# Attention weight-value products as two 64-column halves over 128 key rows, one accumulator bank a unit

## The diff under test

`av(n)` takes all 128 key rows in one matmul for each head: two matmuls, each 128 rows by 64 columns, write partitions 0 to 63 and 64 to 127 of one bank. The bank is 4 for even units and 5 for odd ones. VectorE copies that one bank out at the end of a unit, and adds nothing. The batch's weight-value products come after both score foursomes; before, they stood between them. Unit 31's last small products, done after the loop, all use bank 4.

```diff
@@ def av(n)
+            b = 4 + u % 2
             if kt == 0:
-                take(4)
-                take(5)
-            for rr_ in range(2):
-                for hh in range(2):
-                    hd = 2 * p + hh
-                    ins = h.matmul(PS[hh * 64:(hh + 1) * 64, (4 + rr_) * 512:(5 + rr_) * 512],
-                                   lhsT=V[rr_ * 64:(rr_ + 1) * 64, kt, hd * 64:hd * 64 + 64],
-                                   rhs=PT(n)[rr_ * 64:(rr_ + 1) * 64, hh * 512:(hh + 1) * 512],
-                                   start=kt == 0, stop=kt == NKT - 1)
+                take(b)
+            for hh in range(2):
+                hd = 2 * p + hh
+                ins = h.matmul(PS[hh * 64:(hh + 1) * 64, b * 512:(b + 1) * 512], lhsT=V[:, kt, hd * 64:hd * 64 + 64],
+                               rhs=PT(n)[:, hh * 512:(hh + 1) * 512], start=kt == 0, stop=kt == NKT - 1)
             ins.then_inc(s["av"], 1)
             if kt == NKT - 1:
-                leave(4, (s["avc"], u + 1))
-                leave(5, (s["ave"], u + 1))
+                leave(b, (s["ave"], u + 1))
@@ tensor, the loop over the batches
             if 2 * b + 2 < NSTEP:
                 qk(2 * b + 2)
+            if 2 * b + 3 < NSTEP:
+                qk(2 * b + 3)
             for n in av_steps(b):
                 av(n)
-            if 2 * b + 3 < NSTEP:
-                qk(2 * b + 3)
             for kind, i, part, nparts, bk in SLOTS[b]:
                 fill(kind, i, part, nparts, bk)
@@ tensor and vector, behind the loop
-            (den, turn, spread)[j](31, (4, 5, 4)[j])
+            (den, turn, spread)[j](31, 4)
@@ vector, read_values(u)
             w.wait_ge(s["av"], NKT * u + NKT)
-            copy(xs, bank(4)).then_inc(s["avc"], 1)
-            w.wait_ge(s["avc"], u + 1)
-            tt(xs, xs, bank(5), ALU.add).then_inc(s["ave"], 1)
+            copy(xs, bank(4 + u % 2)).then_inc(s["ave"], 1)
```

More of the change, by code:

```diff
@@ L38 @@
  kln krs qra qrs fps fe fs ff ch che gx gxe pq pqe pp ppd px pxd ar arh ard
- qk exp av add avc ave den rp turn rT spr attn m0 m1 m2 m3 t0 t2 d1 d3 mt
+ qk exp av add ave den rp turn rT spr attn m0 m1 m2 m3 t0 t2 d1 d3 mt
  po eg x1 pg pu sg act pd dg dx drs fin
@@ L1227, in vector @@
             if j < 3:
-                (reciprocals, turned, scale)[j](31, (4, 5, 4)[j])
+                (reciprocals, turned, scale)[j](31, 4)
             if j == 2:
```

## The program it belongs to

```python
def one_block(q_blk):       # q (B, 128, 4 kv, 4 group, 64), k and v (B, 2304, 4, 64)
    s = jnp.einsum('bqkgd,btkd->bkgqt', q_blk, k).astype(jnp.float32) * scale
    p = jax.nn.softmax(s, axis=-1).astype(v.dtype)
    return jnp.einsum('bkgqt,btkd->bqkgd', p, v)      # the weight-value products
...
merged = g_attn * (attn @ w_attn_proj) + g_four * (fourier_mix(four) @ w_fourier_proj)
x = x + gt_m * (merged @ w_o)
x = x + gt_f * swiglu(modulate(rms_norm(x, g_norm_ffn[layer]), sh_f, sc_f), w_gate_up[layer], w_down[layer])
```

## Baseline

| | |
|---|---|
| time before, median of 3 runs | 1462.21 us (1460.8 to 1622.99) |
| profiled execution | 1458.17 us, its slowest core's span 1456.6 us |
| busy in the span: PE, DVE, ACT | 1283.7 us (88%), 839.2 us (58%), 819.0 us (56%) |
| attention stage, 147.2 to 868 us (720.8 us): PE, DVE, ACT busy | 637.84, 563.90, 616.72 us |
| granted clock, 147.2 to 400 us and 400 to 868 us | 0.92, 0.99 |
| exp, 128x1024 | 576 of 1040 ns |
| score matmuls, weight-value matmuls, 64x64x512 each | 2304 and 2304, mean 403 and 386 ns |
| TensorE's idle time before scores that an exp ended | 15.8 us, 27 times |
| ScalarE's idle time before exps that scores ended | 64.1 us, 84 times |

### One profiled run, no edit

How to read it: one execution, slowest core, us unless ns; L and a number is a source line. 1 busy time by engine, 2 the same in 40 slices (tenths; PEclk the granted TensorE clock), 3 DMA queues, 4 the chain that set the end, 5 groups by cost and what they waited for, 6 DMA issues and landing times.

```text
span 1456.6 us, 28382 instructions; the slowest of 8 cores (1447.3 to 1456.6 us)
## 1 busy us (share of the span) xinstructions
PE 1283.7 (88%) x10096; PEld 570.4 (39%) x10096; DVE 839.2 (58%) x1270; ACT 819.0 (56%) x1053; POOL 143.4 (10%) x187
## 2 busy tenths in 40 slices
PE   2466988878789888989999998999999999999997
PEld 1453333333233333333333333454444444444443
DVE  1476777886678777888777773584121121223443
ACT  5254987877789887988899981374111111111101
POOL 1000211211021221110000000120000000000000
PEclk9978999998999999999999999999999999999999
DMA  9942331310221211322243439664345331113331
GB/s 211 249 84 59 59 67 30 60 59 9 52 43 36 51 29 35 69 52 47 46 72 69 72 72 206 128 181 166 66 80 87 59 73 30 29 58 116 116 116 58
DMA packets 24224, 116.50 MB, mean 80 GB/s; under 512 B 3581, under 2 KB 3734, under 8 KB 19990
## 3 DMA queue, kind: packets, MB, share of 16 engines
q0 software_dynamic: 9072, 65.54, 25.5%
q1 hardware_dynamic: 15014, 49.14, 10.2%
HBM read 163.42 MB, written 16.78 MB: 124 GB/s over the span
## 4 chain that ended last, share of the span: by engine, by line
PE 65%; DVE 10%; DMA 9%; issue 8%; ACT 6%; POOL 2%; DVEq 0%; SPq 0%; ACTq 0%; POOLq 0%
PE PS L417 39%; PE PS L775 10%; PE PS L497 8%; DVE SB L944 6%; PE PS L513 5%; ACT SB L903 4%; DMA x_scratch<-SB 3%; DMA SB<-w_kv 3%; DMA SB<-w_mix 2%; POOL SB L1286 1%; DVE SB L955 1%; DMA SB<-x 1%; DVE SB L952 1%; DVE SB L1011 1%; PE PS L619 1%
## 5 line engine op out<-in xcount | busy, mean ns | idle before, releaser
L417 PE MATMUL PS<-SB 128*128 128x512 bf16 (+1 forms) x3328 | 760.7, 378 | 54.1 <-DVE SB L944 12.7
L903 ACT ACTIVATE SB<-PS 128x1024 bf16<-128x1024 f32 x576 | 559.8, 1040 | 72.8 <-PE PS L497 64.1
L944 DVE TENSOR_TENSOR SB<-SB 128x2048 bf16<-128x2048 bf16 (+8 forms) x531 | 464.7, 886 | 62.1 <-POOL SB L1286 8.8
L417 PEld LDWEIGHTS PS<-SB 128*128 128x128 bf16 x3328 | 307.2, 99 | 454.6 <-issue 165.0
L944 DVE TENSOR_TENSOR SB<-PS,SB 128x512 f32<-128x512 f32 (+3 forms) x262 | 172.1, 674 | 333.4 <-PE PS L417 246.9
L497 PE MATMUL PS<-SB 64*64 64x512 bf16 x2304 | 238.7, 403 | 19.6 <-ACT SB L903 15.8
L934 ACT ACTIVATE SB<-PS 128x512 f32<-128x512 f32 x88 | 52.4, 597 | 241.2 <-PE PS L417 237.2
L513 PE MATMUL PS<-SB 64*64 64x512 bf16 x2304 | 173.7, 386 | 14.1 <-DVE SB L944 13.6
L775 PE MATMUL PS<-SB 128*128 128x512 bf16 x704 | 152.1, 379 | 1.0 <-DVE SB L944 1.0
L497 PEld LDWEIGHTS PS<-SB 64*64 64x64 bf16 x2304 | 72.1, 106 | 152.1 <-issue 128.2
L775 PEld LDWEIGHTS PS<-SB 128*128 128x128 bf16 x704 | 68.7, 98 | 84.4 <-issue 1.5
(11 more groups left out here) (68 smaller groups left out, 405.5 us busy)
## 6 DMA issues: line engine op xcount, KB each, us to landing
SB<-w_mix POOLq DMA_DIRECT2D x32, 896.0 KB, 9.0
SB<-x SPq DMA_DIRECT2D x32, 512.0 KB, 10.4
SB<-w_ada POOLq DMA_DIRECT2D x12, 1024.0 KB, 10.4
SB<-w_gu POOLq DMA_DIRECT2D x11, 1024.0 KB, 9.7
x_scratch<-SB SPq DMA_DIRECT2D x16, 512.0 KB, 6.2
SB<-x_scratch SPq DMA_DIRECT2D x16, 512.0 KB, 3.2
out<-SB SPq DMA_DIRECT2D x16, 512.0 KB, 2.6
SB<-w_dn POOLq DMA_DIRECT2D x2, 2048.0 KB, 20.9
```

What stands on the lines that cost most here:

```text
L417: ins = h.matmul(out, lhsT=lhs(k), rhs=rhs(k), start=k == 0, stop=k == n - 1 and not more)
L903: h.activation(out=PT(n), in_=bank((n % 2) * 2, 2), func=AF.Exp, scale=1.0).then_inc(s["exp"], 1)
L944: return h.tensor_tensor(out=out, in0=a, in1=b, op=op)
```

## Forecast, written ahead of the run

The prediction took TensorE's order of work to set the end of most attention batches. Its terms, 20 + 5 - 12 - 7 = +6 us on the kernel before, gave 1468 us, with a range of 1438 to 1500 us.

## Timing with the edit

Change in run time: +2.2%.

The kernel after takes 1493.68 us (1493.28 to 1494.48), the kernel before 1461.51 us beside it: 32 us slower, ratio 1.0224, 95% interval [1.0204, 1.0244]. The profiled execution's slowest core has a span of 1492.2 us.

The account below looks back on a forecast made before the run.

Parts of the forecast that it names:

- The two halves run together: Attention stage, weight-value products on TensorE: the two 64-column halves overlap, four matmuls in 0.43 us.
- A third change of form: TensorE, attention batches: three changes of matmul shape instead of two, 288 x 0.1 = 29 us, of which 20 counted.
- VectorE's relief: VectorE: 32 additions of 0.68 us removed, 22 us mostly off the path, counted as 7 us gained.
- Less slack for the exp: Second scores on TensorE move up 0.43 us, nearer the exp freeing their banks: 5 us added to 15.8 us of waits.
- TensorE's order sets the end of most batches: Attention stage, 147 to 868 us: TensorE, busy 637.84 of 720.8 us, sets the pace; the change acts there only.
- Bank waits gone, minus 12 us: Weight-value products on TensorE: waits for accumulator banks, 13.6 us, removed as units alternate; 12 us counted as gained.
- The slower one: Weight-value halves on TensorE don't overlap: 288 x 0.43 us, near 1590 us; slower by over 2% given 0.23.
- the faster one: TensorE halves need no change of form, VectorE's relief counts in full: near 1436 us; faster by over 2% given 0.10.

## Afterwards

### Why the prediction was wrong

The forecast was no change, 1468 us with a range up to 1500 us; it came out 32 us slower, inside the range but past the 2% within which it was expected with a chance of 0.67. The main cause is the order, not the form. A foursome is the four score matmuls of one step. With the products left as they were and only the second foursome of each batch moved up to the first, the kernel took 1490.63 us against 1459.68: 31 of the 32 us.

The cause within the order is the pair of exps. ScalarE begins a batch's two exps 0.63 us behind the start of the first foursome, needs 1.94 us for both, and the next batch's second foursome, which takes over the banks of the second exp, starts 0.14 us behind its end. That makes 2.71 to 2.72 us from a batch's first foursome to the next batch's second one, whatever the order. A batch of four 128x128 products beside its scores and weight-value products takes TensorE 1.96 us. In the old order the second foursome came 0.67 us behind the first, after 1.96 + 0.67 = 2.63 us, and was 0.09 us too early for its banks. Side by side it comes 0.24 us behind the first, after 2.20 us, and stands still for 0.51 us (about 0.40 us with the 2.08 us batch of the new form, by the same sum; this one was not read from a timeline). Everything behind it on TensorE stands too, and ScalarE then waits for scores in turn, 77.7 us against 64.1. A second foursome that starts right behind the exp was found in 199 of 287 batches, against 111 in the old order, and in 183 in the kernel after.

With the exps halved, two take 1.08 us, the 2.72 us become 1.85, and both orders have slack: they took 1433.78 us (new) and 1440.73 us (old), so the loss is gone. Placing the products ahead of both foursomes cost the same 31 us (1489.59 us), so it is the adjacency that costs, and not that the products come late.

Point by point:

- **The two halves run together: right.** Two 128x64 matmuls take 0.21 us, four take 0.43 us plus the change of form.
- **A third change of form, when TensorE goes from one shape of matmul to another, about 0.1 us a batch: right as a price at TensorE.** Scores, scores, products took 1.11 us against 0.99. By the Trainium skill ("TensorEngine Tiling (Array Packing)", Key Properties), changing the tiling mode drains TensorE; the traces fit this, at 0.10 to 0.12 us for each change. The prediction counted 288 batches, 29 us, and put 20 into the sum; products stand in 255 batches only, so its own price makes 26 us. With the third change removed (one full-width matmul a step, half of the products left out) the kernel took 1481.22 us, 12 us less. Two more changes a batch in the old order, net of the bank waits and VectorE's relief, cost 13 us (1472.35 us). The kernel after spends much of its stage waiting for exps, and time added to TensorE falls partly into these waits.
- **Less slack for the exp, 5 us: wrong, and this is the step that failed.** The direction was named, but the size was guessed from the old waits, 15.8 us in 27 places. In the starts of the matmuls 111 second foursomes were already right behind their exp in the old order, most of them with under 0.05 us of idle time to show for it; in the 1.96 us batch 0.42 of the 0.43 us by which the second foursome moved up turned into standing still. The premise in front of it, that TensorE's order sets the end of most batches, missed the same thing: ScalarE was busy 616.72 of 720.8 us. Measured: 31 us in place of 5, with the waits at 41.6 us in 104 places.
- **Bank waits gone, minus 12 us: the wait went, from 13.6 to 0.3 us,** but with the order alone it was already down to 7.3 us, so not all of this is the alternating banks. The time that it and the lighter VectorE (839.2 us busy before, 819.0 after) gave back was not measured by itself. On top of the order, the change of form and both gains together came to +3 us, where the prediction had 20 - 12 - 7 = +1 us. That these two numbers lie so near is no proof of the three terms: with the exps halved the same sum was +8 us.
- **The tails.** The slower one, halves that don't overlap, did not occur; the faster one, a form change without a price, neither. The prediction's own terms for the faster one, 1462 + 5 - 12 - 22, make 1433 us and not 1436.

### What to carry to other kernels

Where two engines hand buffers to each other in turn and both are near full, work between two productions is slack, and not delay. Before moving two of them together, add up the chain through the consumer, here 0.63 + 1.94 + 0.14 = 2.71 us, and set it against the producer's time for a round plus the distance between its two productions, here 1.96 + 0.67 us before and 1.96 + 0.24 us after. The idle times of the old order don't show how near it is to that limit; the distances of starts do. Try the order and the form of a change as separate kernels, since the larger diff need not carry the larger cost. When one engine's order is changed, look at what the other engines' own order was built for: with TensorE's other work put between the foursomes, and the readers' order left alone, the kernel took 1509.14 us, 50 us more than before.

### What was not expected of the hardware

A change of the matmuls' form costs TensorE 0.10 to 0.12 us by the starts in the timeline, but with 192 more such changes (half of the products moved behind the other work) only 6 us were seen at the end, while TensorE's waits for exps fell by 10 us. With ScalarE's exps halved, the new form cost 8 us on top of the new order although it ended 24 us of waits for VectorE, which is near the full price. With the halved exps, which take 220 us off that line (559.8 to 339.5 us busy), the kernel before gained only 19 us (1459.68 to 1440.73), and the one with the new order alone 57 us (1490.63 to 1433.78): ScalarE was nearly full, and yet it held up the old order only little. What holds that kernel then wasn't tried.
